# The second block's output projection as seven products of quadrants

## Chip, core and metric

The kernel runs on one core of one Trainium2 chip. Its time is device microseconds (us) from start to end of one execution; the median of the runs counts. TensorE multiplies matrices, VectorE, ScalarE and GpSimd work element by element, SyncE's queue and GpSimd's queue issue transfers. Each engine has its own list of instructions, which it takes in order, and waits on semaphores for the others.

## The reference, cut to what matters

Two blocks follow one another over 512 tokens of width 1024, in f32. The change is in the second:

```python
m = jax.nn.sigmoid(g_a) * y_a + jax.nn.sigmoid(g_b) * y_b
h = layer_norm(DEEPNORM_ALPHA * h + m @ w_out[l], ln1_g[l], ln1_b[l])
f = jnp.square(jax.nn.relu(h @ w_ff1[l])) @ w_ff2[l]
```

`m` is 512 x 1024, `w_out` 1024 x 1024. Tokens 0 to 255 and 256 to 511 are the two halves of rows (m = 0, 1), features 0 to 511 and 512 to 1023 the two halves of the inner side (k) and of the columns (n).

## The kernel before

Every large product is made with three matmuls, on operands split into a rounded upper part (`hi`, ScalarE rounds it) and the lower remainder (`lo`, VectorE subtracts: the helper `lower`). The helper `three` is L624 to L626. TensorE runs one list of weight blocks (`block_list`): block n is loaded by SyncE's queue (L3124), rounded (L1274), lowered (L1861) and multiplied. The blocks `g_b` are the last gate; ScalarE puts the sigmoid into the bank (L1599), VectorE multiplies it into `R` (L2645), frees the bank, and adds the other branch (`add_branches`, L2392), which counts `m_ready` up to 8. `R` is then m, turned: features on partitions, tokens along the row.

Behind `g_b` stand four blocks `w_out2`: (inner half 0, 1) x (column half 0, 1). For each of four tiles of 128 tokens (j), four chunks of the inner side are multiplied with 512 columns. Banks 2 to 5 hold the four tiles. For each inner half, m is rounded (L1342) and lowered once per block (`split_x`). VectorE folds each bank with `add_half` (L2545) into the residual `RES`, which GpSimd's queue has brought back from memory (L3092). The last two blocks are run together, tile by tile (`tm_pair`), so that tiles 0 and 1 are finished early: `center_rows` and `scale_rows` make their layer norm (GpSimd makes the root, `rstd`, L3004 and L3005), TensorE turns them (`turn_row`, L779) between the products of tiles 2 and 3, ScalarE copies and rounds the turned rows, and `h1_rows_lo` lowers them.

The feed-forward's first two blocks (`ff1_pair_by_halves`) follow, by halves of the tokens. The first matmul of the first half waits for `h1_lo`, both lower halves of tile 0 and the first of tile 1; tiles 2 and 3 are turned within it. The second block's weights (`W2`) are loaded, rounded (L1603) and lowered early, in the projection's first block. GpSimd lowers the first block's weights itself (`split_own`, L3010).

The input and output projections of the first block, the second block's v and the feed-forward are already made from seven products of quadrants, in the same way as the change does it.

Of the kernel before, what the change touches and what calls it, by code (L numbers as in the profile page):

```python
# [102 lines left out]
def two_blocks(nc, a, out, x1_spill, m_spill, s_spill):  # L103
# [227 lines left out]
    with ctx:  # L331
# [276 lines left out]
        def _(pe):  # L608
# [128 lines left out]

            def tm_pair(n, groups, e, own, turn_one=None, turns=None):

                w = [weights(n - 1 + b, (WH, WL)) for b in range(2)]
                x = [staged(0), staged(own)]
                n0 = n + 1 - groups
                for b, j in ((0, 0), (0, 1), (1, 0), (1, 1), (0, 2), (1, 2), (0, 3), (1, 3)):
                    g, key = groups - 2 + b, ("tm", n0, j)
                    if j == 0:
                        pe.wait_ge(w_lo, n + b)
                        pe.wait_ge(x_lo, e + b + 1)
                    if g == 0:  # L750
                        take(2 + j, key)
                    for kk in range(4):
                        xh, xl = x[b](kk)
                        last = three(bank[2 + j][:, :], xh[:, tile_of(j)], xl[:, tile_of(j)], w[b][0][:, kk, :], w[b][1][:, kk, :],
                                     g == 0 and kk == 0, b == 1 and kk == 3)
                    if b:
                        give(last, key)
                    elif j == TT - 1:
                        n_used[0] += 1
                        last.then_inc(w_used, 1)  # L760
                        block_done[n - 1] = (w_used, n_used[0])
                    if turn_one and (b, j) in turns:
                        turn_one(turns[b, j])
                b, u = turn["tm", n0, TT - 1]
                block_done[n] = (bank_full[b], u + 1)

            def staged(slot):

                h, l = quarters(XH[slot][:, :]), quarters(XL[slot][:, :])
                return lambda kk: (h[:, kk, :], l[:, kk, :])  # L770
# [2517 lines left out]
```

## Time and profile before

| what | value |
|---|---|
| median of three runs | 1051.36 us (1051.34 to 1053.21) |
| span of the profiled execution, first to last instruction | 1049.6 us |
| the profiled execution's time beside its span | about 1.8 us lie around it, if it ran like the median; it was not timed apart |
| TensorE busy | 1040.1 us, 99% |
| VectorE busy | 802.4 us, 76% |
| ScalarE busy | 542.5 us, 52% |
| GpSimd busy | 95.2 us, 9% |
| projection, its first product to the feed-forward's first | 678.60 to 723.94 us |

A busy share is an average over the whole program. Within a stage, what counts is which wait ends last. Matmuls overlap, so that their starts and not their durations show their rate.

### The profile page before, as it was taken

The page shows a single profiled execution, that of the slowest core. Times are in us where ns is not written, and L with a number is a line of the kernel's source. Part 1 is how long each engine was busy: PE and PEld are TensorE (multiplying, and loading weights), DVE is VectorE, ACT ScalarE, POOL GpSimd, SP SyncE. Part 2 cuts the span into 40 slices and gives each one's busy share as a digit, 9 for nine tenths or more (in the row PEclk, how much of TensorE's full clock was granted, in tenths as well). Part 3 has the DMA queues.
Part 4 walks back from the last instruction along what each step waited for, and adds up shares of the span by engine and source line. Part 5 has one row for each costly group of instructions (what it writes and reads, how often), then busy time and mean ns, then how long its engine had stood idle before and what let it go on. Part 6 is the DMA issues. An engine that isn't in the chain of part 4 may idle for free.

```text
span 1049.6 us, 13915 instructions
## 1 busy us (share of the span) xinstructions
PE 1040.1 (99%) x5668; PEld 903.1 (86%) x5668; DVE 802.4 (76%) x915; ACT 542.5 (52%) x632; POOL 95.2 (9%) x108
## 2 busy tenths in 40 slices
PE   9999999999999999999999999999999999999997
PEld 8788888888888888888888888889999999888885
DVE  5778878678966787877877544678887776897897
ACT  7576653464544644355445533443556656655560
POOL 1301000000112010001101000023000000220200
PEclk9999999999999999999999999999999999999999
DMA  9847322323973665323323312361222433999962
GB/s 324 241 114 163 96 80 81 91 81 114 234 153 113 206 122 160 119 81 101 92 71 121 115 45 81 121 228 54 80 82 81 130 112 124 188 206 244 186 215 80
DMA packets 96064, 139.88 MB, mean 133 GB/s; under 512 B 5149, under 2 KB 59805, under 8 KB 95873
## 3 DMA queue, kind: packets, MB, share of 16 engines
q1 hardware_dynamic: 77808, 97.43, 28.2%
q0 software_dynamic: 17904, 41.43, 19.3%
q8 instruction: 45, 0.74, 0.3%
q10 hardware_dynamic: 288, 0.13, 0.1%
q14 instruction: 19, 0.15, 0.0%
HBM read 134.25 MB, written 4.73 MB: 132 GB/s over the span
## 4 chain that ended last, share of the span: by engine, by line
PE 98%; DMA 1%; DVE 0%; SPq 0%; ACT 0%; DVEq 0%; issue 0%
PE bank L624 31%; PE bank L625 31%; PE bank L626 31%; PE bank L779 2%; PE bank L974 1%; PE bank L898 1%; PE bank L1023 1%; DMA w_raw<-in_w_mem_kv 1%; PE bank L998 0%; PE bank L830 0%; PE bank L831 0%; DVE residual L2917 0%; DVE w_lo L1861 0%; ACT w_hi L1711 0%; PE bank L953 0%; SPq L3132 0%
## 5 line engine op out<-in xcount | busy, mean ns | idle before, releaser
L1861 DVE TENSOR_TENSOR w_lo<-w_raw,w_hi 128x2048 fp32r<-128x2048 f32 (+2 forms) x81 | 174.6, 2158 | 90.6 <-ACT w_hi L1274 70.4
L624 PE MATMUL bank<-act_t_hi,w_hi 128*128 128x512 f32 (+1 forms) x592 | 225.8, 381 | 0.0
L626 PE MATMUL bank<-act_t_hi,w_lo 128*128 128x512 f32 (+1 forms) x592 | 223.8, 378 | 0.0
L625 PE MATMUL bank<-act_t_lo,w_hi 128*128 128x512 f32 (+1 forms) x592 | 223.6, 378 | 0.0
L626 PEld LDWEIGHTS bank<-act_t_hi,w_lo 128*128 128x128 f32 x592 | 111.4, 188 | 20.9
L625 PEld LDWEIGHTS bank<-act_t_lo,w_hi 128*128 128x128 f32 x592 | 111.5, 188 | 20.0
L624 PEld LDWEIGHTS bank<-act_t_hi,w_hi 128*128 128x128 f32 x592 | 111.4, 188 | 20.0
L1274 ACT ACTIVATE w_hi<-w_raw 128x2048 fp32r<-128x2048 f32 (+1 forms) x48 | 88.9, 1855 | 29.4 <-PE bank L626 29.4
L624 PE MATMUL bank<-w_hi,hidden_hi 128*128 128x512 f32 x216 | 84.1, 389 | 0.0
L625 PE MATMUL bank<-w_lo,hidden_hi 128*128 128x512 f32 x216 | 84.0, 389 | 0.0
L626 PE MATMUL bank<-w_hi,hidden_lo 128*128 128x512 f32 x216 | 84.0, 389 | 0.0
L1861 DVE TENSOR_TENSOR w_ff_lo<-w_raw,w_ff_hi 128x1024 fp32r<-128x1024 f32 x49 | 59.6, 1222 | 28.7 <-ACT w_ff_hi L1540 28.7
L1540 ACT ACTIVATE w_ff_hi<-w_raw 128x1024 fp32r<-128x1024 f32 x49 | 51.7, 1054 | 42.9 <-DVE w_raw L2594 20.8
L1762 ACT ACTIVATE w_hi<-w_raw 128x2048 fp32r<-128x2048 f32 x28 | 53.5, 1911 | 28.1 <-DMA w_raw<-in_w_ff 24.4
L624 PE MATMUL bank<-act_t_hi,w_ff_hi 128*128 128x256 f32 x224 | 63.4, 283 | 0.0
L625 PE MATMUL bank<-act_t_lo,w_ff_hi 128*128 128x256 f32 x224 | 63.4, 283 | 0.0
L626 PE MATMUL bank<-act_t_hi,w_ff_lo 128*128 128x256 f32 x224 | 63.4, 283 | 0.0
L624 PEld LDWEIGHTS bank<-w_hi,hidden_hi 128*128 128x128 f32 x216 | 40.5, 188 | 8.6 <-DVE w_lo L1861 0.2
L626 PEld LDWEIGHTS bank<-w_hi,hidden_lo 128*128 128x128 f32 x216 | 40.5, 188 | 8.5
L625 PEld LDWEIGHTS bank<-w_lo,hidden_hi 128*128 128x128 f32 x216 | 40.5, 188 | 8.2
L624 PE MATMUL bank<-h_sum_hi,w_ff_hi 128*128 128x256 f32 x168 | 47.5, 283 | 0.0
L625 PE MATMUL bank<-h_sum_lo,w_ff_hi 128*128 128x256 f32 x168 | 47.5, 283 | 0.0
(448 smaller groups left out, 2334.0 us busy)
## 6 DMA issues: line engine op xcount, KB each, us to landing
w_raw<-in_w_in SPq DMA_DIRECT2D x38, 1024.0 KB, 5.3
w_raw<-in_w_ff POOLq DMA_DIRECT2D x16, 1024.0 KB, 14.8
w_raw<-in_w_ff SPq DMA_DIRECT2D x28, 512.0 KB, 4.9
w_raw<-in_w_ff SPq DMA_DIRECT2D x13, 1024.0 KB, 7.4
w_vo_sums<-in_w_in POOLq DMA_DIRECT2D x8, 1024.0 KB, 9.0
w_raw<-in_w_out SPq DMA_DIRECT2D x8, 1024.0 KB, 5.2
w_vo_sums<-in_w_in SPq DMA_DIRECT2D x6, 1024.0 KB, 5.3
w_out_sums<-in_w_out POOLq DMA_DIRECT2D x4, 1024.0 KB, 9.5
```

The lines of the kernel that those rows point to most:

```text
L624: pe.matmul(dst, lh, rh, start=start, stop=False, skip_group_check=onto)
L625: pe.matmul(dst, lh, rl, start=False, stop=False, skip_group_check=onto)
L626: return pe.matmul(dst, ll, rh, start=False, stop=stop, skip_group_check=onto)
L779: last = pe.transpose(dst[:, tile_of(i)], src(i), IDENT[:, :])
L898: last = pe.matmul(dst[:, c:c + P + 1], PP[h % 2][:, w:w + P], V[:, i, h, :], start=i == 0, stop=i == j)
L974: last = pe.matmul(dst[:, tile_of(i)], KEP[:, c:c + P], QEC[:, c:c + P], start=True, stop=True)
L1023: last = pe.matmul(dst[:, tile_of(j)], VH[:, j, tile_of(g)], WST[:, g, :], start=True, stop=True)
L1274: act.activation(WH[slot_of(n)][:, c0:w], raw_of(n)[:, c0:w], ACT.Copy).then_inc(w_hi, 1)
L1540: act.activation(UPH[g % FF1_SLOTS][:, :, :], up_place(i), ACT.Copy).then_inc(up_hi, 1)
L1762: act.activation(MH[split_slot(p)][:, :], MRAW[s][:, :], ACT.Copy).then_inc(w_hi, 1)
L1861: return dve.tensor_tensor(dst, src, hi.bitcast(f32), ALU.subtract)
```

## The change

Quadrants of m are A(m,k), of `w_out` B(k,n). Seven products replace eight; each is two tiles of 128 tokens by 512 columns over four chunks. Their left operands are A00, A01, and four sums of quadrants of m (VectorE, `wo2_m_sum`) and A11; the right ones B00, B10, B11 and sums of quadrants of the weights. The sums of weights are not made by an engine: three quadrants are loaded, and GpSimd's queue issues four transfers that add another quadrant onto a buffer when the sum before has been rounded and lowered (`add_w_out2`). TensorE's order is P1, P2, P5, P6, P3, P7, P4. P1, P6, P7 and P4 go one onto the other in banks 2 and 3: VectorE reads the running sum between them into the residual (`wo2_part_fold`), and TensorE waits for that before it goes on in the same bank. P3 goes onto P5 in banks 4 and 5; P2 has banks 6 and 7. Row tiles 0 and 1 are complete after P2 and P3, tiles 2 and 3 after P7 and P4. The turned rows 0 and 1 now stand within and behind P4. `W2` is loaded after P5, its lowering stands behind `h1_rows_lo(0)`. The weights of P1, P3, P5 and P2 are prepared within the last three gate blocks. The four blocks `w_out2`, `tm_pair` and `split_x` go.

The core of the diff (renamed counters, buffer placements and the old functions' removal left out):

```diff
+WO2_RIGHT = (P1, P3, P5, P2, P7, P6, P4)
+WO2_LEFT = (P1, P2, P5, P6, P3, P7, P4)
+WO2_SLOT = {P1: 0, P5: 1, P3: 2, P2: 3, P7: 4, P6: 0, P4: 3}
+WO2_LEFT_SLOT = {P1: 0, P2: 1, P5: 2, P6: 3, P3: 0, P7: 4, P4: 5}
+WO2_RAW = {P1: 0, P5: 0, P6: 0, P4: 0, P3: 1, P7: 1, P2: 2}
+WO2_PART = {P1: 0, P5: 2, P6: 4, P7: 6}
...
+    def wo2_product(i, between=None):
+        wh, wl = (four_chunks(t) for t in wo2_right(i))
+        lh, ll = wo2_left(i)
+        pe.wait_ge(vo_lo, WO2_SPLITS + WO2_RIGHT.index(i) + 1)
+        pe.wait_ge(x_lo, E_WO2 + WO2_LEFT.index(i) + 1)
+        b0 = {P1: 2, P6: 2, P7: 2, P4: 2, P5: 4, P3: 4, P2: 6}[i]
+        onto = {P6: 0, P3: 2, P7: 4, P4: 6}.get(i)
+        for t in range(2):
+            key = ("wo2", b0, t)
+            if onto is None:
+                take(b0 + t, key)
+            else:
+                pe.wait_ge(vo_added, WO2_ADDS + onto + t + 1)
+            for kk in range(4):
+                last = three(bank[b0 + t][:, :], lh[:, kk, tile_of(t)], ll[:, kk, tile_of(t)], wh[:, kk, :], wl[:, kk, :],
+                             onto is None and kk == 0, kk == 3, onto is not None)
+            if i in WO2_PART:
+                last.then_inc(vo_first, 1)
+            else:
+                give(last, key)
+            if between and t == 0:
+                between()
+        if i in WO2_PART:
+            wo2_done[i] = (vo_first, WO2_PARTS + WO2_PART[i] + 2)
+        else:
+            b, u = turn[key]
+            wo2_done[i] = (bank_full[b], u + 1)
+    def w_out2_products():
+        for i in (P1, P2, P5, P6, P3, P7):
+            wo2_product(i)
+        wo2_product(P4, lambda: turn_row("h1T", h1_done, 0))
+        turn_row("h1T", h1_done, 1)
...
-    ff1_pair_by_halves({(0, 0, 5): 2, (1, 0, 3): 3})
+    ff1_pair_by_halves({(0, 1, 3): 2, (1, 0, 3): 3})
...
+                    if c == 4: wo2_right_hi(P5)
+    def wo2_right_hi(i):
+        r = WO2_RAW[i]
+        if i in (P1, P3, P2):
+            act.wait_ge(quad_raw[WO2_QUEUE[r]], 16 * WO2_LOADED[r])
+        else:
+            act.wait_ge(quad_sum[WO2_QUEUE[r]], 16 * {P5: 1, P6: 2, P4: 3, P7: 1}[i])
+        if i in (P1, P3):
+            for t in range(2):
+                full(act, ("o2", TT - 1, t))
+        if i == P5:
+            for t in range(2):
+                full(act, ("oT", TT - 1, t))
+        if i == P2: act.wait_ge(*block_done[ff1_0 - 2])
+        if i == P7: act.wait_ge(*block_done[ff1_0 - 1])
+        if i == P6: act.wait_ge(*wo2_done[P1])
+        if i == P4: act.wait_ge(*wo2_done[P2])
+        act.activation(wo2_right(i)[0][:, :], ORAW[r][:, :], ACT.Copy).then_inc(vo_hi, 1)
+    def wo2_left_hi_of(i):
+        if i == P1: act.wait_ge(m_ready, 4)
+        if i == P2:
             act.wait_ge(m_ready, KC)
+            act.wait_ge(*block_done[ff1_0 - 1])
+        if i in (P5, P6, P3, P7): act.wait_ge(vo_sum, WO2_SUMS + (P5, P6, P3, P7).index(i) + 1)
+        if i == P3: act.wait_ge(*wo2_done[P1])
+        if i == P4: act.wait_ge(vo_lo, WO2_SPLITS + WO2_RIGHT.index(P7) + 1)
+        act.activation(wo2_left(i)[0][:, :, :], wo2_left_of(i), ACT.Copy).then_inc(x_hi, 1)
+    def w_out2_operands():
+        wo2_left_hi_of(P2)
+        wo2_right_hi(P7)
+        wo2_left_hi_of(P5)
+        wo2_right_hi(P6)
+        wo2_left_hi_of(P6)
+        wo2_left_hi_of(P3)
+        wo2_left_hi_of(P7)
+        wo2_left_hi_of(P4)
+        wo2_right_hi(P4)
+        act.wait_ge(*wo2_done[P6])
+        split(ff1_0)
+        act.wait_ge(w2_loaded, 16)
+        act.activation(W2H[:, :], W2[:, :], ACT.Copy).then_inc(w2_hi, 1)
...
+        if n == ff1_0 - 3: wo2_right_hi(P1)
+        if n == ff1_0 - 2: wo2_right_hi(P3)
+        if n == ff1_0 - 1:
+            wo2_right_hi(P2)
+            wo2_left_hi_of(P1)
...
+    def wo2_m_sum(i):
+        if i == P5:
+            dve.wait_ge(m_ready, KC)
+            dve.wait_ge(*block_done[ff1_0 - 1])
+            ins = dve.tensor_tensor(OSUM[:, :, :], m_quadrant(1, 0), m_quadrant(1, 1), ALU.subtract)
+        if i == P6: ins = dve.tensor_tensor(OSUM[:, :, :], OSUM[:, :, :], m_quadrant(0, 0), ALU.subtract)
+        if i == P3:
+            dve.wait_ge(vo_sum, WO2_SUMS + 2)
+            ins = dve.tensor_tensor(m_quadrant(0, 1), m_quadrant(0, 1), OSUM[:, :, :], ALU.add)
+        if i == P7: ins = dve.tensor_tensor(m_quadrant(0, 0), m_quadrant(0, 0), m_quadrant(1, 0), ALU.subtract)
+        ins.then_inc(vo_sum, 1)
+    def wo2_rows(m, n, t):
+        return RES[:, 2 * m + t, 512 * n:512 * n + 512]
+    def wo2_part_fold(i, t):
+        r = wo2_rows(*{P1: (0, 0), P5: (1, 1), P6: (0, 1), P7: (1, 1)}[i], t)
+        dve.wait_ge(vo_first, WO2_PARTS + WO2_PART[i] + t + 1)
+        b = bank[(4 if i == P5 else 2) + t]
+        if i == P7:
+            dve.wait_ge(vo_added, WO2_ADDS + WO2_PART[P5] + t + 1)
+            ins = dve.tensor_tensor(r, r, b[:, :], ALU.subtract)
+        else:
+            ins = dve.scalar_tensor_tensor(r, r, ALPHA, b[:, :], ALU.mult, ALU.subtract if i == P6 else ALU.add)
+        ins.then_inc(vo_added, 1)
+    def wo2_last_fold(i, t):
+        key = ("wo2", {P2: 6, P3: 4, P4: 2}[i], t)
+        r = wo2_rows(*{P2: (0, 0), P3: (0, 1), P4: (1, 0)}[i], t)
+        b = full(dve, key)
+        if i != P4:
+            dve.wait_ge(vo_added, WO2_ADDS + WO2_PART[P1 if i == P2 else P6] + t + 1)
+            ins = dve.tensor_tensor(r, r, b[:, :], ALU.add)
+        else:
+            ins = dve.scalar_tensor_tensor(r, r, ALPHA, b[:, :], ALU.mult, ALU.add)
+        free(ins, key)
+        drained(dve, key)
+    def w_out2_operands():
+        wo2_m_sum(P5)
+        wo2_left_lo_of(P2)
+        wo2_left_lo_of(P5)
+        wo2_m_sum(P6)
+        wo2_right_lo(P7)
+        wo2_right_lo(P6)
+        wo2_left_lo_of(P6)
+        dve.wait_ge(x1_back, 16)
+        for t in range(2): wo2_part_fold(P1, t)
+        wo2_m_sum(P3)
+        wo2_part_fold(P5, 0)
+        wo2_left_lo_of(P3)
+        wo2_part_fold(P5, 1)
+        wo2_m_sum(P7)
+        for t in range(2): wo2_last_fold(P2, t)
+        wo2_left_lo_of(P7)
+        wo2_left_lo_of(P4)
+        wo2_right_lo(P4)
+        for t in range(2): wo2_part_fold(P6, t)
+        dve.wait_ge(ln_in, 32)
+        r0 = MT + TT + H + 3 * TT
+        wo2_last_fold(P3, 0)
+        center_rows(0, L1G, TT)
+        wo2_last_fold(P3, 1)
+        wo2_part_fold(P7, 0)
+        scale_rows(0, r0, L1B, 0, h1_done)
+        center_rows(1, L1G, TT)
+        wo2_part_fold(P7, 1)
+        scale_rows(1, r0, L1B, 0, h1_done)
+        h1_rows_lo(0)
+        dve.wait_ge(w2_hi, 1)
+        lower(W2L[:, :], W2[:, :], W2H[:, :]).then_inc(w2_lo, 1)
+        wo2_last_fold(P4, 0)
+        center_rows(2, L1G, TT)
+        h1_rows_lo(1)
+        scale_rows(2, r0, L1B, 0, h1_done)
+        wo2_last_fold(P4, 1)
+        center_rows(3, L1G, TT)
+        scale_rows(3, r0, L1B, 0, h1_done)
+        h1_rows_lo(2)
+        up_lo_of(0)
+        h1_rows_lo(3)
...
+        if n == ff1_0 - 3: wo2_right_lo(P1)
+        if n == ff1_0 - 2: wo2_right_lo(P3)
+        if n == ff1_0 - 1:
+            wo2_right_lo(P2)
+            wo2_left_lo_of(P1)
...
+    def add_w_out2(r, k, n, after):
+        pool.wait_ge(vo_lo, WO2_SPLITS + WO2_RIGHT.index(after) + 1)
+        pool.dma_start(four_chunks(ORAW[r]), wo2_w[k, n], accum_op=ALU.add).then_inc(quad_sum[WO2_QUEUE[r]], 16)
+    add_w_out2(0, 0, 1, P1)
+    add_w_out2(1, 0, 1, P3)
+    add_w_out2(0, 1, 1, P5)
     pool.wait_ge(m_ready, KC)
     pool.dma_start(RES[:, :, :], x1_spill.rearrange("(j p) n -> p j n", p=P)).then_inc(x1_back, 16)
     load_all(L1G[:, :], a["ln1_g_2"][0], ln_in)
     load_all(L1B[:, :], a["ln1_b_2"][0], ln_in)
+    add_w_out2(0, 1, 0, P6)
...
+    for i in range(2):
+        full(sp, ("o2", TT - 1, i))
+    sp.dma_start(four_chunks(ORAW[0]), wo2_w[0, 0]).then_inc(quad_raw[WO2_QUEUE[0]], 16)
+    sp.dma_start(four_chunks(ORAW[1]), wo2_w[1, 1]).then_inc(quad_raw[WO2_QUEUE[1]], 16)
+    sp.wait_ge(w_lo, ff1_0 - 1)
+    sp.dma_start(four_chunks(ORAW[2]), wo2_w[1, 0]).then_inc(quad_raw[WO2_QUEUE[2]], 16)
+    sp.wait_ge(vo_lo, WO2_SPLITS + WO2_RIGHT.index(P2) + 1)
     load(ff1_0, blocks[ff1_0][2])
+    sp.wait_ge(*wo2_done[P5])
+    sp.dma_start(W2[:, :].rearrange("p (k c) -> p k c", k=KC),
+                 a["w_ff1_2"][0].rearrange("(k p) n -> p k n", p=P)[:, :, 256:512]).then_inc(w2_loaded, 16)
```

## Rows read from the trace of the kernel before

**Rows 1.** The page: busy us of each engine; the last chain by engine.

```profile
PE 1040.1 (99%) x5668; PEld 903.1 (86%) x5668; DVE 802.4 (76%) x915; ACT 542.5 (52%) x632; POOL 95.2 (9%) x108
...
PE 98%; DMA 1%; DVE 0%; SPq 0%; ACT 0%; DVEq 0%; issue 0%
```

**Rows 2.** Windows, the stage: its length, engines' busy us (instructions), granted clock, DMA.

```profile
678.60:723.94 45.34, 45.34 (x209) 37.62 (x208) 35.79 (x36) 19.61 (x17) 12.74 (x10) 1.00 0.53 185
```

**Rows 3.** Timeline of TensorE around the stage: start us, duration, instruction.

```profile
644.80 0.58 PE L624 MATMUL bank<-act_t_hi,w_hi 128*128 128x512 f32 x1
...
656.72 0.47 PE L624 MATMUL bank<-act_t_hi,w_hi 128*128 128x512 f32 x1
...
678.60 0.39 PE L624 MATMUL bank<-w_hi,x_hi 128*128 128x512 f32 x1
...
720.34 1.03 PE L779 MATMUL bank<-ident,residual 128*128 128x128 f32 x8
...
721.13 0.48 PE L624 MATMUL bank<-w_hi,x_hi 128*128 128x512 f32 x1
...
723.94 0.28 PE L624 MATMUL bank<-act_t_hi,w_hi 128*128 128x256 f32 x1
...
748.70 0.28 PE L624 MATMUL bank<-act_t_hi,w_ff_hi 128*128 128x256 f32 x1
```

**Rows 4.** Timeline of VectorE, in and behind the stage (xN: equal neighbours).

```profile
679.50 0.69 DVE L2645 TENSOR_TENSOR r_silu<-r_silu,bank 128x512 f32<-128x512 f32 x1 [1.58 <-ACT bank L1599]
...
693.90 4.49 DVE L1861 TENSOR_TENSOR x_lo<-r_silu,x_hi 128x2048 fp32r<-128x2048 f32 x2
...
698.30 2.13 DVE L2545 SCALAR_TENSOR_TENSOR residual<-residual,bank 128x512 f32<-128x512 f32 x3
...
709.52 0.69 DVE L2396 BATCH_NORM_STATS2 bn<-residual 128x6 f32<-128x512 f32 x1
...
710.49 1.28 DVE L2572 SCALAR_TENSOR_TENSOR residual<-residual,mean_var,ln_g_all 128x1024 f32<-128x1024 f32 x1
...
733.26 1.29 DVE L1861 TENSOR_TENSOR act_t_lo<-bank,act_t_hi 128x512 fp32r<-128x512 f32 x2 [0.61 <-ACT act_t_hi L1611]
...
745.33 2.35 DVE L1861 TENSOR_TENSOR h_sum_lo<-h_t,h_sum_hi 128x1024 fp32r<-128x1024 f32 x2
...
750.00 1.23 DVE L1861 TENSOR_TENSOR act_t_lo<-h_t,act_t_hi 128x1024 fp32r<-128x1024 f32 x1
```

**Rows 5.** Timeline of ScalarE: a gate drained, weights rounded, a left operand rounded.

```profile
650.68 0.66 ACT L1599 ACTIVATE bank<-bank,vector_columns_sb 128x512 f32<-128x512 f32 x1 [4.64 <-PE bank L626]
...
668.51 1.91 ACT L1274 ACTIVATE w_hi<-w_raw 128x2048 fp32r<-128x2048 f32 x1
...
739.37 1.06 ACT L1741 ACTIVATE h_sum_hi<-h_t 128x1024 fp32r<-128x1024 f32 x1 [2.60 <-DVE h_t L2842]
```

**Rows 6.** Timeline of GpSimd: a lower half, a root's first step.

```profile
704.43 4.98 POOL L3010 TENSOR_TENSOR w_lo<-w_raw,w_hi 128x2048 fp32r<-128x2048 f32 x1 [20.69 <-ACT w_hi L1274]
...
710.54 1.28 POOL L3004 TENSOR_SCALAR rstd_tmp<-mean_var 128x1 f32<-128x1 f32 x1 [1.14 <-DVE mean_var L2399]
```

**Rows 7.** Transfers issued at 255, 262, 280, 681 us; last: us to landing.

```profile
w_out_sums<-in_w_out SPq DMA_DIRECT2D x1, 1024.0 KB, 7.2
...
w_out_sums<-in_w_out POOLq DMA_DIRECT2D x1, 1024.0 KB, 12.5
...
w_out_sums<-in_w_out POOLq DMA_DIRECT2D x1, 1024.0 KB, 9.5
...
residual<-x_spill POOLq DMA_DIRECT2D x1, 2048.0 KB, 11.0
```

**Rows 8.** Windows of 1 us at the start, columns as in rows 2.

```profile
1.00:2.00 1.00, 1.00 (x5) 1.00 (x5) 0.00 (x0) 0.27 (x1) 0.01 (x1) 1.00 0.10 28
...
4.00:5.00 1.00, 1.00 (x7) 1.00 (x7) 0.04 (x1) 0.63 (x1) 0.00 (x0) 1.00 1.05 340
...
5.00:6.00 1.00, 1.00 (x11) 1.00 (x11) 0.85 (x2) 0.74 (x2) 0.00 (x0) 1.00 1.01 325
```

More of the change, by code:

```diff
@@ L418, in slot_of @@
         def slot_of(n):
-            return 2 if n - 1 in PAIRED else OTHER_SLOT.get(n, n % 2)
+            return OTHER_SLOT.get(n, n % 2)
         def weights(n, pair):
@@ L736, in tm_block @@
                     block_done[n] = (w_used, n_used[0])
[L738 to L770, printed above, removed]
             def resident(h, l, g):
@@ L1619, in stage @@
-            def stage(n):
-                if n + 1 >= ff1_0:
-                    return
-                name, i = name_of(n + 1)
-                if name == "w_out2":
-                    act.wait_ge(m_ready, 4 if i == 0 else 8)
-                    g, src = i % 2, R
-                else:
-                    return
-                slot = OWN.get(n + 1, i % 2)
-                if i >= 2 and slot < 2:
-                    act.wait_ge(*block_done[n - 1])
-                split_x(slot, src[:, 4 * g:4 * g + 4, :].rearrange("p a b -> p (a b)"))
+                            if c == 4: wo2_right_hi(P5)
@@ new lines, in w_out2_operands @@
+            def w_out2_operands():
[12 more added lines that the diff above has]
+                act.activation(W2H[:, :], W2[:, :], ACT.Copy).then_inc(w2_hi, 1)
+                for j in range(TT):
+                    if j == TT - 1:
+                        up_hi_of(0)
+                    for half in range(2):
+                        key, c = ("h1T", j, half), slice(4 * half, 4 * half + 4)
+                        b = full(act, key)
+                        act.activation(TH[:, c, tile_of(j)], quarters(b[:, :]), ACT.Copy).then_inc(h1_hi, 1)
+                        if j < TT - 1:
+                            free(act.activation(H1T[:, c, tile_of(j)], quarters(b[:, :]), ACT.Copy), key)
+                for half in range(2):
+                    key, c = ("h1T", TT - 1, half), slice(4 * half, 4 * half + 4)
+                    act.wait_ge(h1_lo, 2 * TT - 1 + half)
+                    free(act.activation(H1T[:, c, tile_of(TT - 1)], quarters(bank[6 + half][:, :]), ACT.Copy), key)
@@ L1730, in _ @@
                     vo_side(n, i)
+            w_out2_operands()
             def relus(m):
@@ L2005, in vo_side @@
                     products_lower(0)
-            def split_x(slot, e, src, more=0):
-                dve.wait_ge(x_hi, more + (e + 1))
-                lower(XL[slot][:, :], src, XH[slot][:, :]).then_inc(x_lo, 1)
             def gates_sum():
@@ L2537, in side @@
                 if 2 <= n - GO + 2 < TT: chunk_split(n - GO + 2)
-                if n == WO2 - 1: add_branches(4, 6)
-            def add_half(n0, half, scale, j):
-                key = ("tm", n0, j)
-                b = full(dve, key)
-                r = RES[:, j, 512 * half:512 * half + 512]
-                free(dve.scalar_tensor_tensor(r, r, scale, b[:, :], ALU.mult, ALU.add), key)
-                drained(dve, key)
+                if n == ff1_0 - 1: add_branches(4, 6)
             def rows_lo(name, j, t0):
@@ L3169, in _ @@
             for n in range(GATES + 3, ff1_0):
-                if n == ff1_0 - 1:
-                    for i in range(2):
-                        full(sp, ("o2", TT - 1, i))
-                    sp.dma_start(W2[:, :].rearrange("p (k c) -> p k c", k=KC),
-                                 a["w_ff1_2"][0].rearrange("(k p) n -> p k n", p=P)[:, :, 256:512]).then_inc(w2_loaded, 16)
                 if n == WO + 2:
```

133 lines of the change are left out of this document (42 added, 91 removed).

## The prediction, made before the changed kernel ran

> **What bounds the kernel now.** I read the page's busy shares and its chain first: TensorE is busy 99% of the 1049.6 us span, and 98% of the chain that ended last is TensorE [rows 1]. Then the stage of the change in windows: from 678.60 to 723.94 us TensorE is busy all 45.34 us, VectorE only 35.79 [rows 2]. Its timeline gives the three marks that everything below is measured against: the projection's first product at 678.60, the first product of the feed-forward at 723.94, that stage's end at 748.70 [rows 3]. Last I went through the timelines of VectorE, ScalarE and GpSimd for the prices [rows 4 to 6] and the transfers [rows 7]. The reader should see that TensorE never waits here, that VectorE has under 10 us to spare in the stage, and that nothing is gained unless VectorE can keep up with a shorter TensorE stage.
>
> **What is removed.** Eight products of quadrants (192 matmuls) become seven (168). A matmul takes (45.34 - 2 x 0.79) / 192 = 0.228 us, the 0.79 being one turned row [rows 3]. So 24 x 0.228 = 5.5 us of TensorE go. If nothing else ended later, the feed-forward would start at 718.5 instead of 723.94.
>
> **What is added on VectorE, and where.** The feed-forward's first half can't start before the lower half of row tile 1 of the turned h1 is written (`h1_rows_lo(1)`), and in VectorE's new order that stands behind everything else but rows 2 and 3. The earliest start of this list is the last of `m_ready`, which needs the last gate block from TensorE: multiply at 679.50, then one addition [rows 4], so 680.9. From there to the first half of that lower half, by starts one behind the other [rows 4]:
> - 4 sums of m and 6 lower halves of left operands, 128x1024, 1.13 each (745.33, two in 2.35): 11.3 us.
> - lower halves of three weight sums (P7, P6, P4) and of the feed-forward's second block, which stood at a free place before, 128x2048, 2.20 each (693.90, two in 4.49): 8.8 us.
> - 8 part folds at 0.60, as two instructions of this size stand apart at 733.26, and 5 last folds at 0.72 (698.30, three in 2.13; the last folds wait for their own end): 8.4 us.
> - three tiles centred: one statistic more (0.62), then from a statistic to the subtraction 0.97 (709.52 to 710.49), and the subtraction's 1.28 less the 0.08 by which neighbours overlap (2.29 against 2.20), 2.8 each: 8.4 us.
> - two tiles scaled at 1.20 and three lower halves at 0.60: 4.2 us.
>
> That is 41.1 us: without one wait VectorE would reach the gate at 680.9 + 41.1 = 722.0, only 1.9 us before the 723.94 of now. So the 5.5 us can't be had; the bound is VectorE, and its waits decide the sign.
>
> **Its waits, in order.** ScalarE needs 1.06 us for a rounded left operand and 1.91 for a weight block [rows 5], and its order puts P7's weights between the rounding of P2's and of P5's left operand. VectorE, which lowers P5 next, stands about 1.6 us. P3's left operand is rounded only after VectorE's own sum, with one short fold in between: 0.6. P4's weights: the adding transfer is released when P6's weights are lowered, near 692.1, so it lands at 692.1 plus its price. Landings of such adds are 9.5 in the middle and 12.5 with loads running beside [rows 7]. Here the 2 MB return of the residual (11.0) and two vectors stand ahead of it in GpSimd's queue and the second feed-forward block's load runs beside. I take 10.0, nearer the quiet one because only the end of the two vectors should still run, and 9.5 and 12.5 as ends. ScalarE is free for it at 701.8, so landing at 702.1 and rounding give a VectorE stall of 0.8; each us over 9.7 costs one, each under it nothing. Row tile 0 waits for GpSimd's root, and GpSimd first lowers the feed-forward's first block, 4.98 us [rows 6], now from about 706 instead of 704.43, so until about 711 with the subtraction of tile 0 in its way: 1.1. Tile 1's root: 0.4. Handing over between engines: some 0.1 in each of four places. Sum: 4.9 us.
>
> The 4.98 has a rule beside it. GpSimd's root step took 1.28 us at 710.54, as long as VectorE's two-operand subtraction that began just before it [rows 4, 6]. So the row says that the two exclude one another. The Trainium skill ("SBUF — State Buffer", two separate sides) says that GpSimd and a VectorE operation with two SBUF inputs exclude one another for a whole instruction, whichever starts first. By that rule the centring of tile 0 would stand until GpSimd ends; without it, it would run and the tile would wait for the root alone, 0.5 us sooner; the trace agrees with the rule.
>
> **Before the stage.** P1's weights need 1 MB that can be issued only after the last gated output's products, near 645.0 (they end at 644.80 [rows 3]), with two more loads behind it. A first of two such loads landed 7.2 us after its issue [rows 7], so 652.2; then 1.91 and 2.29 [rows 4, 5] of rounding and lowering on the engines that also drain the gate blocks. The drain that went at 650.68 [rows 5] ends with VectorE's multiply (0.69) near 657.1, while TensorE wants its bank at 656.72 [rows 3]: 0.45 us of stall (0 if the load lands in 5 us, 1.8 if in 8.5). All of the above is later by that.
>
> **What is hidden.** The lowers of P1, P3, P5 and P2's weights (8.8 us) and of P1's left operand lie in VectorE's idle time before 678.6; the three other adds land before 681 and are not asked for sooner; the return of the residual lands by about 692.7 and is folded at 693.2 (0.5 to spare, then one to one). The cleared accumulation flags and the chained banks cost TensorE nothing by themselves; the folds between products do: P7 would wait 1.0 us for P6's fold, P4's two halves 1.1 each for P7's, and these waits are part of the same VectorE chain, not on top of it.
>
> **Sum.** 722.0 + 4.9 + 0.45 = 727.4, against 723.94: 3.5 us later. TensorE's own account agrees: 718.5 + 0.45 + 1.0 + 2.2 + 5.2 of standing before the feed-forward. After it everything is as now, but VectorE has no idle time up to the fourth lowered sum at 751.2, for which TensorE comes at 751.6 (748.70 + 24 matmuls of 0.12) [rows 3, 4]; VectorE's last lower half of h1 (now until 734.55) comes 0.5 later against TensorE than before, so 0.2 more. In all +3.7: 1053.3 in the profiled execution, whose 1049.6 lie 1.8 under the median shown (0.2% of it, start and end of the program), and 1051.36 + 3.7 = 1055.1 in the measure used.
>
> **Rivals.**
> 1. *VectorE without its waits.* The operand order is covered better than I see, the add lands in 9.5 and GpSimd's work costs nothing: a gate between 722.0 and 726.0, so 1049.4 to 1053.4. For it: ScalarE is only half busy here; against: each wait follows from a fixed order. Chance 0.20.
> 2. *TensorE alone decides* (the other side). If the lower half of tile 1 were written by 718.5 + 0.45, the full 5.0 us would be kept: 1046.3. It decides only if VectorE's 41.1 us shrink under 38.1 (719.0 - 680.9) and no wait is left; every price above is a row, so 0.07. The mark for faster by over 0.2% is a gate before 721.8.
> 3. *The clock falls in the stall.* TensorE's longest stop before the feed-forward would be 5.2 us. In the stage as it is there is no stop, and the granted clock reads 1.00 (the 2.4 GHz level) [rows 2]. But at the very start the matmul count is 5 to 7 per us for four us, and 11 from 5 us on [rows 8]: about 25 instead of 44, 1.7 us lost (the granted clock reads 1.00 there too, so it is the count that tells). Once more behind the stop: 1056.8, up to 1060 with the late add. The Trainium skill ("TensorE: Matmul & The Clock Gate", HAM oscillation) warns of re-throttling after idle gaps of some us, where it would cost this; no row here shows it after the start. Chance 0.15.
> 4. *The likeliest*, waits as summed: with the ends of the add (9.5 to 12.5), of the first load (0 to 1.8) and of GpSimd's lock, 1054.0 to 1058.0. Chance 0.58.
>
> **How the numbers follow.** A measurement can tell about 0.2%, 2.1 us, from no change: 1049.3 to 1053.4. Faster is rival 2, 0.07; same is rival 1, 0.20; slower is 3 and 4, 0.73. The range leaves out rival 2, the lower half of 1 and the tip of 3: 1051.8 to 1058.5.
>
> **What would show it.** Right: TensorE stops of about 1 us between products P3, P7 and P4, released by VectorE's residual folds, and one of 4 to 7 us before the feed-forward's first matmul, released by the lowered h1; VectorE busy over 95% from 681 to 727; P4's weights rounded near 702. Wrong, if TensorE runs through to 719 (a price of VectorE misread), if the add lands over 12 us, if a stop stands elsewhere (P6 on the residual's return, or the gate blocks on P1's weights by over 2 us), or if matmuls behind the long stop take twice as long.

## The result and the profile after

The changed kernel takes 1055.51 us (median of 5 runs, 1055.26 to 1056.18), the one before, run beside it, 1051.59 (1051.34 to 1053.21): a ratio of 1.0036, 95% interval 1.0024 to 1.0048, so 3.9 us slower, a small difference but clear of the noise. The profiled execution took 1055.34 us with a span of 1053.5. The page first, the busy time of each engine and the last chain by engine:

```profile
PE 1037.4 (98%) x5644; PEld 900.4 (85%) x5644; DVE 817.4 (78%) x931; ACT 547.2 (52%) x638; POOL 100.2 (10%) x112
...
PE 94%; DVE 3%; ACT 1%; issue 1%; DMA 1%; SPq 0%; DVEq 0%
```

Against [rows 1] TensorE has 24 matmuls fewer, VectorE 15 us of work more, and of the chain TensorE has 4% less, VectorE 3% more. Next the windows: the stage from the projection's first product to the feed-forward's, and single microseconds behind it (columns as in [rows 2]):

```profile
679.06:726.49 47.43, 40.87 (x185) 33.02 (x184) 43.50 (x47) 20.05 (x20) 13.45 (x11) 0.99 0.58 178
726.00:727.00 1.00, 0.51 (x2) 0.54 (x3) 1.00 (x3) 0.00 (x0) 0.76 (x1) 0.50 0.00 0
727.00:728.00 1.00, 1.00 (x7) 1.00 (x6) 1.00 (x1) 0.00 (x0) 0.00 (x0) 0.50 0.09 16
...
729.00:730.00 1.00, 1.00 (x8) 1.00 (x8) 1.00 (x2) 0.00 (x0) 0.00 (x0) 0.79 0.00 0
730.00:731.00 1.00, 1.00 (x11) 1.00 (x10) 0.93 (x3) 0.00 (x0) 0.60 (x1) 1.00 0.00 0
```

The stage got longer, 47.43 against 45.34 us [rows 2], although TensorE is busy 4.5 us less in it; VectorE is busy 43.50 instead of 35.79. Behind the stage the granted clock reads 0.50 (the 1.2 GHz level) for some 3 us, where the stage of the kernel before read 1.00 [rows 2]. TensorE's timeline has the stops:

```profile
706.68 0.47 PE L648 MATMUL bank<-w_hi,m_left_hi 128*128 128x512 f32 x1 [0.25 <-DVE residual L2714]
...
712.96 0.47 PE L648 MATMUL bank<-w_hi,m_left_hi 128*128 128x512 f32 x1 [0.56 <-DVE residual L2712]
...
717.42 0.50 PE L648 MATMUL bank<-w_hi,m_left_hi 128*128 128x512 f32 x1 [0.58 <-DVE residual L2712]
...
720.28 1.04 PE L769 MATMUL bank<-ident,residual 128*128 128x128 f32 x8
726.49 0.55 PE L648 MATMUL bank<-act_t_hi,w_hi 128*128 128x256 f32 x1 [5.18 <-DVE act_t_lo L1909]
...
729.40 0.29 PE L649 MATMUL bank<-act_t_lo,w_hi 128*128 128x256 f32 x1
...
752.62 0.28 PE L648 MATMUL bank<-act_t_hi,w_ff_hi 128*128 128x256 f32 x1
```

These are three short stops, ahead of P7 and of the two halves of P4, and one of 5.18 us for the lower half of row tile 1. From 726.49 to 729.40 stand 13 matmuls, 0.22 us apart; afterwards they are 0.12 apart. VectorE's timeline shows where its list waits:

```profile
681.51 1.23 DVE L2694 TENSOR_TENSOR m_sum<-r_silu 128x1024 f32<-128x1024 f32 x1
...
685.35 1.22 DVE L1909 TENSOR_TENSOR m_left_lo<-m_sum,m_left_hi 128x1024 fp32r<-128x1024 f32 x1 [1.49 <-ACT m_left_hi L1649]
...
696.71 1.23 DVE L1909 TENSOR_TENSOR m_left_lo<-r_silu,m_left_hi 128x1024 fp32r<-128x1024 f32 x1 [0.53 <-ACT m_left_hi L1649]
...
703.64 2.29 DVE L1909 TENSOR_TENSOR w_lo<-w_out_sums,w_hi 128x2048 fp32r<-128x2048 f32 x1 [0.25 <-ACT w_hi L1638]
...
709.32 2.17 DVE L2602 SCALAR_TENSOR_TENSOR residual<-residual,mean_var,ln_g_all 128x1024 f32<-128x1024 f32 x1
...
717.57 1.28 DVE L2611 SCALAR_TENSOR_TENSOR residual<-residual,rstd,ln_b_all 128x1024 f32<-128x1024 f32 x1 [0.21 <-POOL rstd L3097]
...
719.98 2.29 DVE L1909 TENSOR_TENSOR w_ff_block_lo<-w_ff_block,w_ff_block_hi 128x2048 fp32r<-128x2048 f32 x1
...
725.66 1.28 DVE L1909 TENSOR_TENSOR act_t_lo<-h_t,act_t_hi 128x512 fp32r<-128x512 f32 x2
...
753.92 1.23 DVE L1909 TENSOR_TENSOR act_t_lo<-h_t,act_t_hi 128x1024 fp32r<-128x1024 f32 x1
```

The subtraction at 709.32 takes 2.17 us where [rows 4] had 1.28, because of GpSimd's lowering (own_half below shows it). Next come GpSimd's timeline, then the transfer of P4's weights (issued at 692.50), and the end of ScalarE's wait for P1's weights:

```profile
705.49 4.92 POOL L3102 TENSOR_TENSOR w_lo<-w_raw,w_hi 128x2048 fp32r<-128x2048 f32 x1 [11.67 <-ACT w_hi L1296]
```

```profile
w_out_sums<-in_w_out POOLq DMA_DIRECT2D x1, 1024.0 KB, 9.2
```

```profile
650.88 1.92 ACT L1638 ACTIVATE w_hi<-w_out_sums 128x2048 fp32r<-128x2048 f32 x1 [4.38 <-DMA w_out_sums<-in_w_out]
```

### The profile page after: what moved, and what is told of

It reads as the page before. It is cut to its first block, busy times and chain, and to the rows that moved or that the text cites. A ratio compares the mean times of both kernels' runs of the same rounds, so it can differ in the third digit from the quotient of the medians.

```text
span 1053.5 us, 13902 instructions
## 1 busy us (share of the span) xinstructions
PE 1037.4 (98%) x5644; PEld 900.4 (85%) x5644; DVE 817.4 (78%) x931; ACT 547.2 (52%) x638; POOL 100.2 (10%) x112
## 4 chain that ended last, share of the span: by engine, by line
PE 94%; DVE 3%; ACT 1%; issue 1%; DMA 1%; SPq 0%; DVEq 0%
PE bank L648 30%; PE bank L650 29%; PE bank L649 29%; PE bank L769 2%; PE bank L964 1%; PE bank L888 1%; PE bank L1013 1%; DVE w_lo L1909 1%; DMA w_raw<-in_w_mem_kv 1%; PE bank L988 0%; ACT w_hi L1638 0%; PE bank L821 0%; PE bank L820 0%; ACT m_left_hi L1649 0%; DVE residual L2714 0%
## 5 line engine op out<-in xcount | busy, mean ns | idle before, releaser
L1909 DVE TENSOR_TENSOR w_lo<-w_raw,w_hi 128x2048 fp32r<-128x2048 f32 (+2 forms) x78 | 167.8, 2153 | 86.6 <-ACT w_hi L1296 65.2
L1296 ACT ACTIVATE w_hi<-w_raw 128x2048 fp32r<-128x2048 f32 (+1 forms) x44 | 81.4, 1850 | 19.4 <-PE bank L650 19.4
```

What stands on the lines that cost most here:

```text
L1296: act.activation(WH[slot_of(n)][:, c0:w], raw_of(n)[:, c0:w], ACT.Copy).then_inc(w_hi, 1)
L1909: return dve.tensor_tensor(dst, src, hi.bitcast(f32), ALU.subtract)
```

## The experiments

Every run changes the changed kernel. For the traces I take three marks, counted from the projection's first product, because the time of that product itself wanders between 678.5 and 679.6 from trace to trace: the feed-forward's first product (G), the first product of its later part (F, [rows 3] 748.70), and the start of the last matmul (E). Behind F the feed-forward goes on with seven products of its own; its P5, 24 matmuls after F, needs VectorE's fourth lowered sum (753.92 above).

| kernel | us | ratio to before, 95% | G | F | E |
|---|---|---|---|---|---|
| before | 1051.6 to 1051.8 | | 45.34 | 70.10 | 363.39 |
| changed | 1055.51 | 1.0024 to 1.0048 | 47.43 | 73.56 | 366.88 |
| fill | 1053.64 | 1.0009 to 1.0027 | 47.34 | 72.17 | 365.49 |
| act_swap | 1054.14 | 1.0013 to 1.0031 | 45.85 | 72.17 | 365.46 |
| fold_early | 1056.51 | 1.0030 to 1.0058 | 48.15 | 74.22 | 367.55 |
| own_half | 1055.50 | 1.0021 to 1.0046 | 46.46 | 73.88 | 367.20 |
| w2_late | 1053.74 | 1.0009 to 1.0027 | 45.21 | 71.43 | 365.31 |
| w2_late_left | 1054.44 | 1.0015 to 1.0033 | 45.35 | 71.59 | 366.33 |
| fill_left | 1054.60 | 1.0017 to 1.0036 | 47.34 | 72.17 | 366.30 |
| w2_late_fill | 1053.71 | 1.0009 to 1.0027 | 45.21 | 71.44 | 365.34 |
| all4 | 1054.56 | 1.0017 to 1.0035 | 44.24 | 70.56 | 366.18 |
| w2_out_fill | 1051.75 | 0.9992 to 1.0010 | 45.14 | 69.97 | 363.26 |
| swap_fill | 1052.55 | 1.0000 to 1.0018 | 45.86 | 70.70 | 364.04 |
| best | 1052.13 | 0.9995 to 1.0013 | 44.23 | 69.53 | 363.82 |

### The clock: fill

```diff
+ if b == t == 0:
+     for _ in range(24): pe.matmul(bank[0][:, 0:P], ONES, ONES, start=True, stop=True)
```

> 24 matmuls of 128x128 on ones, whose results are overwritten, stand on TensorE between the turned row 1 and the feed-forward's first product; they fill about 4.5 of the 5.2 us for which TensorE stops there. If the fall of the granted clock to 0.50 behind this stop is what costs 1.2 us, the clock stays at 1.00, the feed-forward starts at the same 726.5 and its first 13 matmuls follow at 0.12 instead of 0.21 us. Clock theory alone: 1055.5 - 1.2 = 1054.3 us. Clock theory with VectorE's list as the next bound (fourth lowered sum at 755.2, P5 then due at 754.3): 0.85 us is given back as a stop before P5, 1055.1. If the clock costs nothing: 1055.5. Theory that TensorE's own work counts: 1055.5 + 4.5 = 1060.

TensorE's timeline and the window behind:

```profile
721.11 5.52 PE L1187 MATMUL bank<-ones 128*128 128x128 f32 x48
726.44 0.36 PE L648 MATMUL bank<-act_t_hi,w_hi 128*128 128x256 f32 x1
```

```profile
720.00:730.00 10.00, 10.00 (x88) 9.90 (x87) 9.86 (x13) 2.06 (x4) 2.16 (x2) 1.00 0.00 0
```

The extra work fills the whole stop, G stays, the clock stays at 1.00, and F comes 1.39 us earlier: the fall of the clock cost 1.4. Some 5 us of TensorE's time are worth nothing here. The expected stop before P5 did not come: without the fall TensorE turns tile 2 sooner, VectorE's waits of 0.30, 0.29 and 0.18 us for ScalarE between 733 and 736 are gone, and the fourth lowered sum comes 1.4 us sooner.

### The gate: act_swap, own_half, fold_early

act_swap:

```diff
-wo2_right_hi(P7)
 wo2_left_hi_of(P5)
+wo2_right_hi(P7)
```

> On ScalarE the rounding of P5's left operand (1.04 us) is put in front of that of P7's weights (1.90 us); nothing else is changed. In the changed kernel VectorE waits 1.49 us for it, near the head of its list. Gate theory (VectorE's list up to the lower half of row tile 1 sets the feed-forward's start): the wait goes, the feed-forward starts 1.5 us earlier, near 725.0, and the time falls by 1.5 us from 1055.5 to about 1054.0. Rival, the waits of VectorE's list are swallowed by a later wait (row tile 1 turned and copied by ScalarE, there at 722.9): 0 to 0.3 us. Rival, TensorE's stops at the chained banks count: 0.

TensorE's timeline:

```profile
725.13 0.41 PE L648 MATMUL bank<-act_t_hi,w_hi 128*128 128x256 f32 x1 [5.17 <-DVE act_t_lo L1909]
```

G falls by 1.58, the time by 1.4: a wait at the head of VectorE's list comes out whole at its end, 40 us later. TensorE's stop stays at 5.17, since its short stops belong to the same list.

own_half lowers 512 of the 2048 columns on GpSimd and leaves the others out:

```diff
-pool.tensor_tensor(WL[2][:, :], RAW[n % 2][:, :], ...)
+pool.tensor_tensor(WL[2][:, 0:512], RAW[n % 2][:, 0:512], ...)
```

> GpSimd lowers only the first 512 of 2048 columns of the first feed-forward block's weights (about 1.25 instead of 4.92 us), so those weights' lower part is wrong. If GpSimd's operation holds up VectorE's centring of tile 0 (2.17 us against 1.28 for the other tiles), the centring takes 1.28 us, the feed-forward starts 0.9 us earlier, and the time falls by 0.9 us from 1055.5 to about 1054.6. If the 2.17 us has another cause: 1055.5.

VectorE's timeline, then two windows:

```profile
709.22 1.28 DVE L2602 SCALAR_TENSOR_TENSOR residual<-residual,mean_var,ln_g_all 128x1024 f32<-128x1024 f32 x1
```

```profile
720.00:730.00 10.00, 4.84 (x25) 4.63 (x23) 9.79 (x14) 2.01 (x4) 2.75 (x3) 0.73 0.01 2
730.00:740.00 10.00, 10.00 (x82) 10.00 (x82) 7.05 (x9) 5.35 (x10) 1.23 (x2) 0.93 0.00 0
```

The subtraction takes 1.28 us and G falls by 0.97, so GpSimd's lowering does hold it up. But the clock stays low for longer in this trace: from G to F it takes 27.42 us (26.13 in the changed kernel, 24.83 with fill), and the time is the old one. In the traced run the expectation of the time failed on that. Two of the six runs, 1053.93 and 1054.44, came under the expected 1054.6, the others stood at 1055.5 to 1055.7. The mean granted clock of the two reads 0.997 and 0.996, that of the others 0.994 to 0.997, so the clock is a likely cause of the spread, not a shown one.

fold_early:

```diff
+wo2_part_fold(P7, 1)
 center_rows(1, L1G, TT)
-wo2_part_fold(P7, 1)
```

> On VectorE the second fold of P7 (0.69 us) is put in front of the statistics and centring of row tile 1 (about 2.8 us). The stop of 0.58 us on TensorE ahead of the second half of P4 goes. Theory that the chained banks cost time: the time falls by 0.6 us, to 1054.9. Gate theory: TensorE reaches its stop ahead of the feed-forward 0.6 us earlier and waits 0.6 us longer there, VectorE's list stays as long, and the time stays at 1055.5.

VectorE's timeline:

```profile
717.76 1.28 DVE L2611 SCALAR_TENSOR_TENSOR residual<-residual,rstd,ln_b_all 128x1024 f32<-128x1024 f32 x1 [0.80 <-POOL rstd L3097]
```

Neither theory had it: G comes 0.72 later and the time is 1.0 us longer. The fold had covered part of the wait for tile 1's root, which is now 0.80 instead of 0.21 us. The banks' stops cost nothing by themselves; what counts is what stands in VectorE's waits.

### Behind the gate: w2_late and what was added to it

w2_late:

```diff
-dve.wait_ge(w2_hi, 1)
-lower(W2L[:, :], W2[:, :], W2H[:, :]).then_inc(w2_lo, 1)
 wo2_last_fold(P4, 0)
 center_rows(2, L1G, TT)
 h1_rows_lo(1)
+dve.wait_ge(w2_hi, 1)
+lower(W2L[:, :], W2[:, :], W2H[:, :]).then_inc(w2_lo, 1)
```

> The lowering of the second feed-forward block's weights (2.29 us on VectorE) is moved from in front of the lower half of row tile 1 to right behind it. The changed kernel stands at 1055.5 us, the one before at 1051.6. Gate theory (VectorE's list up to that lower half sets the feed-forward's start, and nothing else holds the end): the feed-forward starts 2.2 us earlier, near 724.3 instead of 726.49, and the time falls by 2.2 us to about 1053.3, or by 3.4 to about 1052.1 if TensorE's stop of about 3 us is too short to bring the granted clock down. Rival, VectorE's whole list up to the last lowered sum: the feed-forward starts 2.2 us earlier too, but the product P5 of the feed-forward, which waits for the fourth lowered sum at about 755.2 us, then stops for 2 to 3 us, and the time stays within 0.5 us of 1055.5. Rival, transfers or the chained banks hold the stage: the start does not move.

TensorE's timeline (its second row is P5 of the feed-forward) and a window:

```profile
724.79 0.55 PE L648 MATMUL bank<-act_t_hi,w_hi 128*128 128x256 f32 x1 [2.99 <-DVE act_t_lo L1909]
...
754.42 0.35 PE L648 MATMUL bank<-act_t_hi,w_ff_hi 128*128 128x256 f32 x1 [0.37 <-DVE act_t_lo L1909]
```

```profile
720.00:730.00 10.00, 7.01 (x46) 6.59 (x45) 9.86 (x13) 2.07 (x4) 2.16 (x2) 0.83 0.01 2
```

G falls by the full 2.2, the clock still falls behind the stop of 2.99 us, and P5 now stops for the fourth lowered sum. If gate and clock were the whole cost, taking both away would reach the kernel before. w2_late_fill (this edit and 12 extra matmuls) tries it:

> The late lowering of the second block's weights and 12 extra matmuls in the stop of about 3 us that is left. If gate (2.1 us) and clock (1.4 us) are two separate costs and the only ones, both go, and the time is that of the kernel before, about 1051.6 us. If VectorE's list up to the scaling of row tile 3 is the next bound, the turning of tile 3 stops TensorE by about 1.2 us, as it did with the late lowering and the earlier fourth sum where the clock stayed at 1.00, and the time is about 1052.8 us, 0.9 under the late lowering alone. If both edits reach the same cost, 1053.7.

TensorE's timeline, tile 3 turned and P5:

```profile
733.78 1.09 PE L769 MATMUL bank<-ident,residual 128*128 128x128 f32 x8 [1.18 <-DVE residual L2613]
...
753.95 0.35 PE L648 MATMUL bank<-act_t_hi,w_ff_hi 128*128 128x256 f32 x1 [0.37 <-DVE act_t_lo L1911]
```

The clock reads 1.00, and what its fall cost in w2_late (from G to F 26.22 us against 24.83 with fill, so 1.4) comes back as a stop of 1.18 for the scaling of tile 3: from G to F it takes 26.23, and nothing is gained over w2_late. So VectorE's list behind the gate is the next bound. Two attempts to move work out of P5's way, the fourth lowered sum earlier (w2_late_left with w2_late, fill_left with fill):

```diff
+left_sum_lo(turned(TL, 1, 0), turned(H1T, 1, 1), turned(TH, 1, 0), 4)
 up_lo_of(3)
 up_sums(4)
-left_sum_lo(turned(TL, 1, 0), turned(H1T, 1, 1), turned(TH, 1, 0), 4)
```

> As the run with the late lowering of the second block's weights, and besides the fourth lowered sum of rows is put in front of one lowering and one weight sum of the feed-forward (2 x 1.22 us) that only later products need. Gate theory: the same time as without this second edit, 1052.1 to 1053.3 us. Rival, VectorE's whole list up to the last lowered sum: 2.4 us of work leave the list ahead of P5, so the time falls by about 2.2 to 2.4 us against the changed kernel, to about 1053.2, while the first edit alone gave next to nothing.

> The 24 extra matmuls in TensorE's stop, and the fourth lowered sum of rows in front of one lowering and one weight sum that only later products need. Clock theory with VectorE's list as the next bound: the whole 1.2 us, 1054.3 us, where the extra matmuls alone gave 0.4. Clock theory alone: the same 1054.3 in both. No clock cost: 1055.5.

TensorE's waits in w2_late_left from 718 to 800 us, summed by releaser (us, times, longest):

```profile
PE bank L648 <- DVE act_t_lo L1909: 3.0, 1, 3.0
PE bank L769 <- DVE residual L2611: 1.2, 1, 1.2
...
PE bank L648 <- ACT ff_part L1830: 0.6, 1, 0.6
PE bank L648 <- DVE ff_hidden L2947: 0.4, 1, 0.4
```

VectorE's timeline in fill_left, the fourth lowered sum:

```profile
752.28 1.23 DVE L1911 TENSOR_TENSOR act_t_lo<-h_t,act_t_hi 128x1024 fp32r<-128x1024 f32 x1 [2.25 <-ACT act_t_hi L1791]
```

Both lose 0.7 to 1.0 us, where up to 2.4 were expected to be won. In fill_left the sum comes no sooner than in fill (73.46 us from the projection's first product in both), because VectorE reaches it early and stands 2.25 us until ScalarE has rounded it; in w2_late_left it stands 1.44 and gains 0.6. So these two runs do not test the list alone: they bring a new wait into it. P5 doesn't stop in either, but one or two other stops come behind it (0.6 us on ScalarE's copy in both).

all4 is w2_late, act_swap and fold_early with 8 extra matmuls and

```diff
-ff1_pair_by_halves({(0, 1, 3): 2, (1, 0, 3): 3})
+ff1_pair_by_halves({(0, 1, 3): 2, (1, 0, 7): 3})
...
-up_lo_of(0)
 h1_rows_lo(3)
+up_lo_of(0)
```

> The late lowering, the exchanged roundings on ScalarE, P7's second fold early, 8 extra matmuls in the stop, and tile 3 turned 12 matmuls later, with the first feed-forward weights lowered behind its lower half. Gate theory: the feed-forward starts 2.2 + 1.5 us earlier than in the changed kernel, and the turn of tile 3 no longer stops TensorE; 1055.5 - 1.4 - 2.2 - 1.5 = 1050.4 us, 1.2 under the kernel before. If VectorE's list behind row tile 1 binds instead (turn of tile 3, fourth lowered sum), 1 to 2 us come back as stops there, 1051.4 to 1052.4.

VectorE's timeline, then TensorE's:

```profile
735.41 1.29 DVE L1911 TENSOR_TENSOR act_t_lo<-bank,act_t_hi 128x512 fp32r<-128x512 f32 x2 [1.70 <-ACT act_t_hi L1674]
```

```profile
754.52 0.36 PE L648 MATMUL bank<-act_t_hi,w_ff_hi 128*128 128x256 f32 x1 [2.07 <-DVE act_t_lo L1911]
```

The gate is the earliest but one, 44.24, which is 1.1 us before that of the kernel before; yet E is 2.8 us later than there. VectorE stands 1.70 us for the late turn, the fourth sum is late by that, and P5 stops 2.07.

### Work taken away instead of moved: w2_out_fill, swap_fill, best

w2_out_fill leaves the lowering of `W2` out; TensorE reads `W2H` in its place:

```diff
-lower(W2L[:, :], W2[:, :], W2H[:, :]).then_inc(w2_lo, 1)
...
-if half == 0 and b == 1: pe.wait_ge(w2_lo, 1)
+if half == 0 and b == 1: pe.wait_ge(w2_hi, 1)
```

> The second feed-forward block's weights are not lowered at all (2.29 us of VectorE's work leave the list); TensorE takes the rounded weights in place of the lower half, so that part of the product is wrong and its time the same. 12 extra matmuls stand in the stop. Compared with the run that lowers late, with the same extra matmuls (1053.7 us, with stops of 1.2 us at the turn of tile 3 and 0.65 us at P5 of the feed-forward). Theory that VectorE's whole list up to the fourth lowered sum is the bound, wherever its pieces stand: everything behind comes 2.2 us earlier, both stops go, and the time is 1.9 to 2.2 us less, about 1051.6 to 1051.8. Theory that only the gate counts and the stops behind it come from elsewhere (turned rows, ScalarE's copies): 1053.7.

The time is 1051.75 us, and E comes 2.08 before that of w2_late_fill. G is the same in the two (45.14, 45.21): 2.29 us of VectorE's work behind the same gate are worth 2.0 us. It is a measurement and not a version to keep, since a part of the product is left out.

swap_fill is act_swap and fill together:

> The two roundings on ScalarE exchanged and 24 extra matmuls in TensorE's stop: a wait taken out of VectorE's list (1.4 us in the run with the exchange alone) and the clock kept (1.4 us in the run with the extra matmuls alone). Here nothing is moved behind the gate, so VectorE's list behind it is 1.4 us earlier as well. Theory that VectorE's list is the bound and the clock a cost beside it: the two add up, 1055.5 - 1.4 - 1.4 = 1052.7 us at most 1053; by the traces' marks 0.7 us over the kernel before. Theory that they reach the same cost: 1053.7 to 1054.1, as each alone.

The time is 1052.55 us: the two add up (1.42 and 1.39 in E alone, 2.84 together), because a wait taken out brings the whole list forward. The run best combines what shortens or covers VectorE's waits: act_swap, 16 extra matmuls and these edits:

```diff
 wo2_part_fold(P5, 0)
+wo2_m_sum(P7)
 wo2_left_lo_of(P3)
 wo2_part_fold(P5, 1)
-wo2_m_sum(P7)
...
-center_rows(0, L1G, TT)
-wo2_last_fold(P3, 1)
+center_rows(0, L1G, TT, lambda: wo2_last_fold(P3, 1))
...
+lower(W2L[:, 0:1024], W2[:, 0:1024], W2H[:, 0:1024]).then_inc(w2_lo, 1)
...
 h1_rows_lo(1)
+lower(W2L[:, 1024:], W2[:, 1024:], W2H[:, 1024:]).then_inc(w2_lo, 1)
...
 center_rows(3, L1G, TT)
+up_sums(1)
 scale_rows(3, r0, L1B, 0, h1_done)
...
-ff1_pair_by_halves({(0, 1, 3): 2, (1, 0, 3): 3})
+ff1_pair_by_halves({(0, 1, 3): 2, (1, 0, 5): 3})
```

> The exchange on ScalarE, P7's sum in front of the lowering of P3's left operand (covers a wait of 0.53 us), the second last fold of P3 in front of the centring of tile 0 (covers 0.7 us behind GpSimd), the first weight sum of the feed-forward in the wait for the root of tile 3 (0.79 us), the second half of the second block's weights lowered behind row tile 1 (1.15 us), tile 3 turned 6 matmuls later, and 16 extra matmuls in what is left of the stop. Theory that VectorE's list is the bound: 1.42 + 0.53 + 0.7 us out of the list before the gate, 1.15 moved behind it, 1.4 of clock; the feed-forward starts at 43.7 us from the projection's first product (45.34 before the change, 47.43 after it), the products of the feed-forward at 68.5 (70.10, 73.56), and the time is about 1.6 us under the kernel before, 1050.2; with stops of up to 1 us left at the turn of tile 3 or at P5, 1051.2. Theory that something else holds the stage at about 2 us over the kernel before: 1053.7.

The time is 1052.13 us, not the 1050.2 hoped for, and not told apart from the kernel before. TensorE's timeline, P5:

```profile
752.99 0.36 PE L648 MATMUL bank<-act_t_hi,w_ff_hi 128*128 128x256 f32 x1 [0.78 <-DVE act_t_lo L1911]
```

The gate came within 0.6 us of the expectation, but the fourth lowered sum ends 73.2 us from the projection's first product, as in swap_fill. Against swap_fill VectorE is rid of its waits of 0.53 and 0.17 us and of 0.55 behind GpSimd, but it stands 0.19, 0.29 and 0.73 us anew for ScalarE's copies of the turned tiles 0 and 3, and half of the lowering of `W2` has only moved behind the gate. VectorE's list is nearly full: the windows from the end of its last addition to m (in the changed kernels, its first operand sum) to the end of the fourth lowered sum, in the kernel before, in the changed kernel and in swap_fill:

```profile
681.33:751.23 69.90, 69.90 (x427) 62.65 (x426) 59.50 (x60) 31.51 (x34) 14.59 (x12) 1.00 0.31 106
```

```profile
681.51:755.15 73.64, 67.08 (x404) 59.62 (x404) 68.77 (x72) 33.79 (x38) 15.54 (x13) 0.98 0.34 104
```

```profile
681.65:752.43 70.78, 70.40 (x452) 63.88 (x452) 68.39 (x72) 33.83 (x38) 15.55 (x13) 1.00 0.36 108
```

VectorE was busy 59.50 of 69.90 us before; with the change it has 9.3 us more to do there, and TensorE without its extra matmuls 70.40 - 5.52 = 64.9 (swap_fill). The engine that was idle for a seventh of the stretch has become the fuller one. No version beat the kernel before.

## Why the prediction was right, and where it was not

The forecast, +3.7 us by VectorE's list, met the +3.9. That the list sets the gate is shown (act_swap, w2_late), but that the number came so near is luck: the sum put the gate 1.4 us too late and the clock at nothing, and the two cancelled.

- **The bound.** Right: TensorE's 5.5 us end as stops, 5.18 + 0.58 + 0.56 + 0.25 = 6.6 in all, released where named, and filling the long one costs nothing (fill). The short ones are about half of the 1.0 to 1.1 expected, and VectorE is busy 43.10 of the 46.00 us from 681 to 727, 94% where over 95% was named. VectorE's 41.1 us of work: from 681.51 to 726.49 are 44.98; less the waits seen, 3.4, that leaves 41.6, hand-overs between engines included.
- **The waits**, 4.9 with the hand-overs, too dear by 1.0. P5's operand 1.49 (1.6) and P3's 0.53 (0.6) were right, and act_swap shows that the first counts whole. P4's weights 0.25 (0.8): the add landed in 9.2, not 10.0, and VectorE was itself later. GpSimd's lowering 0.9 (1.1, shown by own_half), tile 1's root 0.21 (0.4). The Trainium skill ("SBUF — State Buffer", two separate sides) gives the exclusion as a rule; the trace agrees, 2.17 us beside GpSimd and 1.28 without.
- **The stall of 0.45 on P1's weights** did not come; TensorE has no stop there. ScalarE stood 4.38 us for them, until the load landed 5.1 us after its issue at 645.71 and the rounding began at 650.88; 7.2 us [rows 7] and 652.2 were expected. The forecast itself had a stall of 0 for a load of 5 us. Its terms as listed (652.2, 1.91, 2.29, 0.69 against 656.72) also give 0.37, not 0.45.
- **The gate** therefore stands at 47.43 from the first product, 2.1 us later than before. The forecast's 727.4 - 678.6 = 48.8, 3.5 us later, was 1.4 too late: 1.0 by the waits, 0.45 by the stall.
- **The clock** was rival 3, at 0.15 and 1.7 us, and it did come: 1.4 us by fill. This made up for the 1.4 by which the gate was too late. I had a stop of 5.2 us in my own sum and no row against the fall; it should have stood in the likeliest case. By the forecast's own list this was a sign of being wrong: the matmuls behind the long stop take twice as long (0.22 against 0.12 us). So of its sum it was this term, put at nothing, that failed. The Trainium skill ("TensorE: Matmul & The Clock Gate", HAM oscillation) warns of such a fall, and here the trace agrees, 0.50 for some 3 us.
- **"After it everything is as now"** failed in substance, though it cost nothing in this kernel: the late gate and the slow clock gave VectorE just the time it needed. The runs that brought the gate to 45.4 or less with all of VectorE's work still in the list (w2_late, w2_late_left, w2_late_fill, all4, best) met that list at the turn of tile 3 or at P5; fill and swap_fill, which moved no work behind the gate, did not.
- **Rivals 1 and 2.** Rival 1 was nearer than its 0.20: the gate, 678.60 + 47.43 = 726.03, stands just past the upper end of its 722.0 to 726.0, and with the clock kept the time is 1053.64 (fill). Rival 2 fell: the gate is 7 us behind 719.0.

The sum by marks: gate 2.1, clock 1.4, rest 0; 3.5 in E. The other 0.4 of the medians lies before the stage or between runs: the projection's first product itself came 0.46 later in the profiled run. That much was there before P1's weights were even issued: ScalarE's drain of a gate bank stands at 641.50 against 641.04, and TensorE's product behind the first wait for lowered weights at 11.72 against 11.20 us. Over all thirteen traces of changed kernels the projection's first product lies at 678.5 to 679.6. Whether the change puts anything there is open, with one trace of the kernel before.

## What to carry to other kernels

Seven products for eight buy TensorE time with sums, folds and lower halves on the vector engine: add up that engine's list over the whole stretch until it next runs dry, not only to the first gate, and compare it with what TensorE has left. If the list is full, reordering shifts the stop from one place to the next; only work or waits taken out of it count. And a stop of some us that a change leaves on TensorE can cost more than its length, here 1.4 us on top of 5.2, where the clock falls; price the fall in the main sum.
